# Eight cores, a hybrid decoder block: the attention's order of blocks at unit boundaries, and eight buffers of attention weights

### What is the reference?

```
z = q @ k.T / sqrt(64)                 # scores of a query block
sp = where(mask, softplus(z), 0)       # mask: key before query
r = cumsum(sp, keys, reversed)         # from the last key down
a = where(mask, exp(z - r), 0)
out = a @ v
```

### What does the change do?

The blocks keep their computation, but their order of execution changes. The first two blocks of the next unit (16 and 144 wide) are put between the last three blocks of the current one: its third last, next 0, its second last, next 1, its last, then next 2 and so on. S6 keeps the order of the units, because all of them accumulate in OB: up to two S6 are issued per step, each only in a step after that of its block's S5. The buffers of at grow from 4 to 8.

```diff
-    at = [sb("at%d" % i, [128, 2, 512], BF16, o + 2048 * i) for i in range(4)]; o += 8192
+    NAT = 8
+    at = [sb("at%d" % i, [128, 2, 512], BF16, o + 2048 * i) for i in range(NAT)]; o += 2048 * NAT
...
+    units = []
+    for bl in blocks:
+        if bl["first"]:
+            units.append([])
+        units[-1].append(bl)
+    seq_order = list(blocks)
+    exec_order = []
+    for u, cur in enumerate(units):
+        nxt = units[u + 1] if u + 1 < len(units) else None
+        body = cur[(2 if u > 0 else 0):]
+        if nxt is None:
+            exec_order += body
+        else:
+            exec_order += body[:-2] + [nxt[0], body[-2], nxt[1], body[-1]]
+    assert len(exec_order) == len(blocks)
+    blocks = exec_order
...
     pend = []
-    for step in range(NB + 2):
+    s5_step = {}
+    s6_next = 0
+    for step in range(NB + 8):
...
             S5(blocks[step - 1])
-        if 0 <= step - 2 < NB:
-            S6(blocks[step - 2])
+            s5_step[id(blocks[step - 1])] = step
+        for _ in range(2):
+            if s6_next < NB and s5_step.get(id(seq_order[s6_next]), 10 ** 9) < step:
+                S6(seq_order[s6_next])
+                s6_next += 1
```

More of the change, by code:

```diff
@@ L448, in build_program @@
     assert o <= B1_END, o
-    WQ1_OFF = A_LOC + 32768 + 12288 + 8192 + 8192 + 4096
+    WQ1_OFF = A_LOC + 32768 + 12288 + 8192 + 16384 + 4096
     wq1 = [sb("wq1_%d" % k, [128, KC, 128], BF16, WQ1_OFF + 2048 * k) for k in range(3)]
@@ L620, in S5 @@
         z = n % 3
-        ACT(at[n % 4][:np_, :, cs:512], ppv(z)[:np_, :, cs:512], AF.Exp, [("pp", z)], [("at", n % 4)])
+        ACT(at[n % NAT][:np_, :, cs:512], ppv(z)[:np_, :, cs:512], AF.Exp, [("pp", z)], [("at", n % NAT)])
     def S6(bl):
@@ L629, in S6 @@
             hp = hh * 64
-            MM(bank(OB)[hp:hp + 64, cs:512], vp[pb][:np_, kb, hp:hp + 64], at[n % 4][:np_, hh, cs:512], False, bl["last"],
-               [("at", n % 4), ("vp", pb)], [("ps", OB)])
+            MM(bank(OB)[hp:hp + 64, cs:512], vp[pb][:np_, kb, hp:hp + 64], at[n % NAT][:np_, hh, cs:512], False, bl["last"],
+               [("at", n % NAT), ("vp", pb)], [("ps", OB)])
         if bl["last"]:
@@ L666, in build_program @@
                 pend.pop(0)()
+    assert s6_next == NB
     while pend:
```

### What does the profiler show before the change?

How to read it: one execution, slowest core, us unless ns; L and a number is a source line. 1 busy time by engine, 2 the same in 40 slices (tenths; PEclk the granted TensorE clock), 3 DMA queues, 4 the chain that set the end, 5 groups by cost and what they waited for, 6 DMA issues and landing times.

```text
span 2285.9 us, 29305 instructions; the slowest of 8 cores (2267.1 to 2285.9 us)
## 1 busy us (share of the span) xinstructions
PE 1862.9 (81%) x9864; PEld 803.0 (35%) x9864; DVE 812.1 (36%) x1197; ACT 1238.4 (54%) x1832; POOL 161.1 (7%) x231
## 2 busy tenths in 40 slices
PE   3999974358787878787878776599977989989998
PEld 2444431223333333333333322244433434434443
DVE  4588885612222223232222222133223212323212
ACT  6412304538889888889898989211224313334211
POOL 1000000011010100000000000111001100000000
PEclk9999997679999989999999999799988999999999
DMA  7111001053020212121211000544436734344240
GB/s 179 19 10 19 10 1 14 1 60 42 1 33 10 33 11 28 15 28 15 29 15 19 10 1 1 66 41 40 68 118 186 203 108 158 113 156 148 81 158 39
DMA packets 119425, 130.55 MB, mean 57 GB/s; under 512 B 77408, under 2 KB 102112, under 8 KB 111600
## 3 DMA queue, kind: packets, MB, share of 16 engines
q0 software_dynamic: 111472, 101.20, 23.9%
q1 hardware_dynamic: 7808, 27.48, 3.8%
HBM read 158.55 MB, written 22.02 MB: 79 GB/s over the span
## 4 chain that ended last, share of the span: by engine, by line
PE 63%; ACT 14%; DVE 9%; issue 7%; DMA 7%; POOL 0%; DVEq 0%; ACTq 0%; SPq 0%; POOLq 0%
PE pp L212 62%; ACT at L218 5%; ACT et L218 4%; ACT spt L218 2%; DVE St L221 2%; DVE ydve L230 2%; DMA wsl<-wffin_bf 2%; DMA wsl<-wo_bf 2%; DMA wq<-w_in 1%; DVE tt L221 1%; DMA wsb<-w_attn_out 1%; ACT sqj L218 1%; DVE kp L236 1%; DMA xt<-x 1%; ACT L218 1%
## 5 line engine op out<-in xcount | busy, mean ns | idle before, releaser
L221 DVE TENSOR_TENSOR St<-St,spt 128x1024 bf16<-128x1024 bf16 (+2 forms) x320 | 180.6, 564 | 648.0 <-PE pp L212 453.7
L218 ACT ACTIVATE et<-pp 128x1024 f32<-128x1024 f32 (+4 forms) x352 | 293.2, 833 | 84.6 <-PE pp L212 83.2
L218 ACT ACTIVATE spt<-et 128x1024 bf16<-128x1024 f32 (+4 forms) x352 | 307.0, 872 | 43.8 <-ACT et L218 0.7
L212 PE MATMUL pp<-u2T,wsl 128*128 128x512 bf16 x1408 | 310.9, 381 | 5.0 <-DMA wsl<-wffin_bf 3.4
L218 ACT ACTIVATE at<-pp 128x1024 bf16<-128x1024 f32 (+4 forms) x352 | 289.3, 822 | 7.3 <-PE pp L212 6.9
L212 PE MATMUL pp<-spt,negtri 128*128 128x512 bf16 (+4 forms) x704 | 185.6, 345 | 103.3 <-ACT spt L218 101.3
L212 PE MATMUL pp<-uT,wq 128*128 128x512 bf16 (+1 forms) x576 | 146.2, 375 | 70.6 <-DVE kp L236 24.4
L212 PEld LDWEIGHTS pp<-u2T,wsl 128*128 128x128 bf16 x1408 | 136.6, 98 | 173.8 <-issue 15.0
L212 PE MATMUL pp<-St,negones 128*128 128x512 bf16 (+3 forms) x640 | 178.7, 362 | 0.7 <-DVE St L221 0.7
L230 DVE SCALAR_TENSOR_TENSOR ydve<-ubf,dwT,ydve 128x512 f32<-128x512 bf16 x224 | 168.3, 751 | 23.7 <-DVE ydve L230 0.5
L218 ACT ACTIVATE sl<-pp 128x512 f32<-128x512 f32 x88 | 51.8, 597 | 229.4 <-PE pp L212 229.2
(11 more groups left out here) (98 smaller groups left out, 1822.9 us busy)
## 6 DMA issues: line engine op xcount, KB each, us to landing
wsl<-wffin_bf POOLq DMA_DIRECT2D x44, 1024.0 KB, 6.1
wsl<-wo_bf POOLq DMA_DIRECT2D x16, 1024.0 KB, 6.3
wffin_bf<-w_ffn_in POOLq DMA_DIRECT2D x22, 512.0 KB, 9.0
xt<-x SPq DMA_DIRECT2D x16, 512.0 KB, 5.8
h<-x SPq DMA_DIRECT2D x16, 512.0 KB, 9.5
out<-tmpA SPq DMA_DIRECT2D x16, 512.0 KB, 2.6
wq<-w_in POOLq DMA_DIRECT2D x24, 256.0 KB, 7.7
wfo<-w_ffn_out POOLq DMA_DIRECT2D x11, 512.0 KB, 6.7
```

The lines of the kernel that those rows point to most:

```text
L212: P.add("tensor", lambda e: e.matmul(outp, lhsT, rhs, start=start, stop=stop, skip_group_check=skip), reads, writes)
L218: P.add("scalar", lambda e: e.activation(out=outp, in_=in_, func=func, **kw), reads, writes)
L221: P.add(eng, lambda e: e.tensor_tensor(out=outp, in0=in0, in1=in1, op=op), reads, writes)
```

### How fast was the old version?

| what | value |
|---|---|
| the two timed runs | 2283.08 and 2483.6 us (median 2383.34) |
| profiled execution, own time | 2287.49 us |
| its span on the slowest core | 2285.9 us |
| PE busy over the span | 1862.9 us (81%) |
| ACT busy over the span | 1238.4 us (54%) |
| DVE busy over the span | 812.1 us (36%) |
| attention, first et to last at | about 467 to 1439 us of the span |
| et, spt, at, 352 each, busy | 293.2, 307.0, 289.3 us |

### What did the forecast say?

ACT sets the attention's pace; its waits for PE, about 67 us, bound the gain. Gain 7 to 15 us, loss 3 to 12 us, buffers nothing: about -4 us from 2283.08, hence 2279 us, 8 times in 10 between 2250 and 2310.

### Did it help?

New time over old: 1.014, so slower.

| what | before | after |
|---|---|---|
| median | 2282.98 us (6 runs) | 2313.65 us (7 runs) |
| ratio, 95% interval | | 1.014 [1.0126, 1.0155] |
| profiled execution, own time | 2287.49 us | 2316.03 us |
| its span, slowest core | 2285.9 us | 2314.5 us |
| attention, first et to end of last at | 467.0 to 1438.8: 971.8 us | 470.6 to 1473.7: 1003.1 us |

The ratio leaves out runs in which one die was held at a lower clock, such as the 2483.6 us. The kernel became 1.4% slower. The attention alone became 31.3 us longer, which is the size of the 30.7 us between the medians. What lies before it was 3.6 us longer and what lies behind it 6.3 us shorter, in profiles of two different cores (1 before, 0 after).

The account below looks back on a forecast made before the run.

Parts of the forecast that it names:

- The step that failed: PE's 0.94 us wait between two units' S6 hides partly behind ACT's wider at; 0.1 to 0.4 us lost per boundary, 3 to 12 us.
- The mechanism: At a unit boundary both S6 come in one step, and PE stands still 0.94 us for the copy of OB.
- the term: Loss from PE's added wait for the copy of OB: 0.1 to 0.4 us per boundary, 3 to 12 us.
- such a wait, of 1.20 us: ACT's wait before the first block of 512, after PE's 1.18 us wait for a projection's copy; said to stay.
- The gain: Mixing narrow with wide blocks removes ACT's narrow waits: about 0.24 to 0.5 us at 31 boundaries, 7 to 15 us.
- the narrow ones that the prediction had in mind: ACT's waits among the narrow blocks at a unit boundary, 0.24 us at the one shown, which mixing removes.
- The bound: ACT's waits for PE in the attention, about 67 us of 2283, 2.9%, limit what any reordering can give.
- The rival named as the strongest: Whole 0.94 us stall, zeros and extra S6 reach ACT at 31 boundaries: 53 us, 2336 us; slower by over 2%: 0.08.
- the 23.0 us: One ACT wait in the attention, taken as the start of the stage and left out of the about 67 us.
- the work behind it: At each unit boundary, the zeros (0.38 us) and the extra S6 (about 0.4 us) following the stall on PE.
- eight buffers of at cost nothing: More buffers of at in the attention cost nothing and only make the late S6 possible.

### Why was the prediction wrong?

The forecast was 2279 us, no change; measured were 2313.65 us, 1.4% slower and just above the range's 2310.

**The main cause.** S6 is the step in which PE adds a block's attention weights (at) times v into the one PSUM bank OB. The change makes the S6 of a unit's last block and the S6 of the next unit's first block meet in one step. PE, which runs its instructions in order, then stands still for 0.94 us while DVE copies OB out, and everything behind it waits, among it the scores that ACT needs for its next exponential, et. With the copy reading another place, so that only this wait went (the kernel then leaves out the attention's result), the attention took 970.7 us in place of 1003.1 us and the kernel was back at 0.9965 [0.9944, 0.9985] of the kernel before. With the next unit's first S6 held back by one step, and the new order of blocks kept, it took 965.3 us and 0.9965 [0.9951, 0.9980]. The Trainium skill says in "Perfetto Trace Analysis", section Optimizing Tensor Performance, Matmuls, that independent matmul groups should rotate through different PSUM banks so that ACT's or DVE's copying out of one overlaps the next group's matmuls. The trace shows the price of not doing so, the 0.94 us at a boundary after the change; no run here tries a second bank.

**The step that failed.** The prediction found this wait, with its 0.94 us, and then took only 0.1 to 0.4 us of it as lost per boundary, 3 to 12 us in its sum, on the ground that the rest hides behind a wider at on ACT. Almost nothing of it hid. At one boundary, taking the wait away shortened ACT's idle time from 2.16 to 1.15 us, by 1.01 us. Over all 31 boundaries, ACT's waits for the scores right behind that step came to 59.3 us with the stall and to 28.1 us without it (21.1 us before the change): 31.2 us, which is 1.01 us each. The mechanism was right; the term is about 31 us.

At 27 of the 31 places ACT was already waiting for PE before the change (0.77 us at the boundary just named), so a further delay of PE could not hide. The prediction had a row that says so: it quoted such a wait, of 1.20 us, and called it unchanged. At that very boundary the new order alone brought the wait down to 0.53 us, and the stall put 1.00 us on it, 1.53 us in all. Nor was a wait of 0.00 us a sign of slack: at the three boundaries inside the last pair ACT waited 0.00 us before the change and with the stall taken out, and 0.70, 0.75 and 1.23 us with it.

**The gain.** Mixing narrow blocks with wide ones was to give 7 to 15 us. With the stall taken out the kernel was 0.35% faster than before, 8 us; in the profiles the median attention of the eight cores, without one wait for weights, fell from 950.2 to 944.4 us (942.5 us with the S6 held back). So the size was right, at its lower end. The reason was right only in part. With the stall taken out, the waits before the 272 wide block, the narrow ones that the prediction had in mind, gave 4.4 us (11.2 to 6.8), and those before the blocks of 512 further on in a unit another 8.5 us (19.8 to 11.3); the waits before at, which the prediction did not expect to move, took 7.5 us back (6.9 to 14.4).

**The bound and the rival.** That all waits of ACT together bound the gain at 67 us held. One row was misread: the 23.0 us are not the start of the stage but follow a wait of PE for the weights of the next pair's projections (20.7 us), ahead of the first unit's block of 512; it is there in the changed kernel too (21.9 us) and altered no sum. The rival named as the strongest, the whole stall and the work behind it reaching ACT at every boundary, came nearest, at 53 us: the stall reached ACT in full, 31.2 us, but the work, taken as 0.78 us a boundary, cost only 4.5 us over all 31 (0.45 us at the boundary named above), and the gain paid part of it.

**The buffers.** That eight buffers of at cost nothing was right: alone they gave 1.0004 [0.9989, 1.0020].

### What carries over to other kernels?

When blocks of two accumulations are interleaved, look at where their sums meet: with one PSUM bank, the last matmul of one sum, the copy out and the first matmul of the next form a chain, and an engine that runs in order must have other work between them. Moving the first matmuls of the next sum one step later, behind work that is ready, was enough here and took no further bank: the kernel took 2278.93 us in place of 2313.65 us. And a stall in front of what the pacing engine needs next is to be counted in full, unless rows show slack there: here 1.01 us of waiting came of each 0.94 us of stall, mostly where ACT already waited, and 0.70 to 1.23 us where it had not waited at all. How wide the work of that engine is nearby did not help.

### What was not expected of the hardware?

The stall also went with a lower clock of PE in one order of blocks and not in another. In the kernel with the old order of blocks, with only the S6 of a unit's last block issued one step later, so that it meets the next unit's first, the granted clock over 600 to 1080 us was 0.90, against 0.97 before that edit. After the same stall of 0.95 us, at the same place in two pairs, the matmul with zeros took 0.38 us at a clock of 1.00 and ACT waited 1.45 us, or it took 0.59 us in a stretch at 0.54 and ACT waited 2.25 us. In the changed kernel itself, with a stall of 0.94 us at its boundaries, the clock was 0.98. Why one order lost the clock and the other did not stays open.
